# Issuing four narrow adaLN gate projections ahead of the nine wide projections of a transformer block, instead of between and behind them

### What is the reference?

```python
shift, scale, gate = jnp.split(s_lat @ w_mod[layer] + b_mod[layer], 3, axis=-1)
shift_c, scale_c, gate_c = jnp.split(s_ctx @ w_mod[layer] + b_mod[layer], 3, axis=-1)
x_in = x * (1.0 + scale[:, None, :]) + shift[:, None, :]
c_in = h_ctx * (1.0 + scale_c) + shift_c
...
p = h @ w_in            # 256 latent and 256 context rows, 2048 deep
...
x = _post_norm(x, gate[:, None, :] * y, ln_g[layer], ln_b[layer])
```

### Which lines change?

The gate jobs stand first in the list.

Before, the list was five wide jobs, then four pairs of a wide job and a gate job, so that the stage ended with a gate job. Now it is the four gate jobs and then the nine wide jobs. The same list orders the loads of the store, so the six quarters loaded ahead of the stage are now the first six of the sixteen gate quarters. No other job changes.

```diff
-        a_and_gate = a_first[:5] + [x for pair in zip(a_first[5:], gate_jobs) for x in pair] + a_first[9:]
-        a_and_gate += gate_jobs[len(a_first[5:]):]
-        jobs = a_and_gate + lat_jobs + a_gate
+        jobs = gate_jobs + a_first + lat_jobs + a_gate
...
-        project(nc, "gemm_a", store, lambda k, tb: cond[:, 0, k, :] if tb == "gate" else xt(512)(k, tb), a_and_gate, mods_beside)
+        project(nc, "gemm_a", store, lambda k, tb: cond[:, 0, k, :] if tb == "gate" else xt(512)(k, tb), gate_jobs + a_first, mods_beside)
```

### What did one profiled run look like?

The page is one execution under the profiler, slowest core; times in us unless marked ns, Lnnn a source line. Parts: engine busy times, 40 slices in busy tenths (PEclk is TensorE's granted clock), DMA queues, the critical chain, the costliest instruction groups (busy, mean ns, idle before and its releaser), DMA issues. The chain is left out here.

```text
span 4239.1 us, 59498 instructions
## 1 busy us (share of the span) xinstructions
PE 3862.0 (91%) x25261; PEld 1968.5 (46%) x25261; DVE 1502.7 (35%) x2700; ACT 656.7 (15%) x1346; POOL 554.2 (13%) x802
## 2 busy tenths in 40 slices
PE   8899996899769999888999999888988999899998
PEld 1354443345334444444444444443436667665443
DVE  0499994462122200532100024234533333332311
ACT  0100001103410000231110000233431112111000
POOL 0011101102000000110000011441112232221100
PEclk9999998999879999998999999999999999999999
DMA  8778986753464555525555487547763333334562
GB/s 296 287 287 298 348 303 239 271 204 98 173 240 169 174 168 182 174 80 221 185 168 168 145 324 281 171 139 247 237 215 97 105 100 99 101 93 146 203 227 100
DMA packets 357965, 822.68 MB, mean 194 GB/s; under 512 B 25492, under 2 KB 61612, under 8 KB 350772
## 3 DMA queue, kind: packets, MB, share of 16 engines
q1 hardware_dynamic: 256988, 485.10, 34.7%
q0 software_dynamic: 72544, 275.55, 18.1%
q10 hardware_dynamic: 28172, 58.27, 3.6%
HBM read 698.02 MB, written 120.82 MB: 193 GB/s over the span
## 5 line engine op out<-in xcount | busy, mean ns | idle before, releaser
L1051 PE MATMUL gemm_a_g_ps<-store_w,turned 128*128 128x512 f32 (+1 forms) x1152 | 454.8, 557 | 2.4 <-PEq L205 2.4
L828 DVE SCALAR_TENSOR_TENSOR pmods_acc<-pmods_w,cond,pmods_acc 128x512 f32<-128x512 f32 x600 | 424.1, 748 | 23.9 <-issue 0.9
L1051 PE MATMUL out_c_g_ps<-store_w,turned 128*128 128x512 f32 (+1 forms) x1024 | 399.3, 552 | 0.0
L1051 PEld LDWEIGHTS gemm_a_g_ps<-store_w,turned 128*128 128x128 f32 x1152 | 208.5, 190 | 248.2 <-issue 248.2
L2285 PE MATMUL scan_g_ps<-store_w,turned 64*64 64x512 f32 x2048 | 300.4, 623 | 21.4 <-PEq L1421 14.0
L1051 PEld LDWEIGHTS out_c_g_ps<-store_w,turned 128*128 128x128 f32 x1024 | 184.5, 190 | 213.8 <-issue 213.8
L1051 PE MATMUL att_a_g_ps<-store_w,turned 128*128 128x512 f32 x512 | 238.1, 598 | 13.8 <-PEq L3074 10.0
L1051 PE MATMUL gemm_hq_g_ps<-store_w,turned 128*128 128x512 f32 x512 | 222.1, 597 | 7.3 <-PEq L3074 7.3
L1051 PE MATMUL out_a_g_ps<-store_w,turned 128*128 128x512 f32 x512 | 220.3, 592 | 1.1 <-PEq L205 1.1
L1051 PE MATMUL out_a_g_ps<-store_w,turned_c 128*128 128x512 f32 x512 | 220.2, 592 | 0.0
L1051 PE MATMUL feat_g_ps<-store_w,turned 128*128 128x512 f32 x384 | 181.9, 622 | 21.7 <-ACT feat_stage L1668 13.6
(11 more groups left out here) (437 smaller groups left out, 4971.5 us busy)
## 6 DMA issues: line engine op xcount, KB each, us to landing
store_w<-in_w_in SPq DMA_DIRECT2D x160, 1024.0 KB, 5.5
pmods_w<-in_w_mod POOLq DMA_DIRECT2D x40, 2048.0 KB, 11.9
store_w<-in_a_w_in SPq DMA_DIRECT2D x48, 1024.0 KB, 9.0
store_w<-in_c_w_in SPq DMA_DIRECT2D x48, 1024.0 KB, 5.1
mods_w<-in_w_mod SPq DMA_DIRECT2D x32, 1024.0 KB, 9.4
store_w<-in_a_w_out SPq DMA_DIRECT2D x32, 1024.0 KB, 5.0
s_feat<-feat_o POOLq DMA_DIRECT2D x16, 1536.0 KB, 8.8
store_w<-in_w_branch SPq DMA_DIRECT2D x48, 512.0 KB, 3.6
```

The costliest lines, as they stand in the source:

```text
L828: v.scalar_tensor_tensor(a, src, x, a, ALU.mult, ALU.add)
L1051: mm = pe.matmul(to, lhs, self.store.slot[i % self.store.NS][:, k, :width], start=first, stop=last)
```

### How long did it take before?

| what | value |
|---|---|
| median of 3 runs (lowest to highest) | 4244.11 us (4241.15 to 4244.31) |
| profiled execution: its time, span in the profile | 4241.15 us, 4239.1 us |
| TensorE busy, share of the span | 3862.0 us, 91% |
| VectorE, ScalarE, GpSimd busy | 1502.7, 656.7, 554.2 us |
| `pmods` loads on GpSimd's queue | 40 of 2048 KB |
| `store_w` loads from `a_w_in` on SyncE's queue | 48 of 1024 KB in the program |

### What did the forecast say?

TensorE, waiting for gate quarters, was to close the stage instead of VectorE, at 678 instead of 650.2 us: 28 us later, less 2 us of idle time. 4244 + 26 = 4270 us, between 4254 and 4281.

### What happened to the run time?

The kernel now needs 1.3% more time.

The changed kernel takes 4298.67 us (median of 4 runs, 4289.09 to 4306.84) against 4244.21 us before: ratio 1.0128, interval 1.0103 to 1.0152. It is 54.5 us slower; 26 us were forecast. The profiled execution has a span of 4299.8 us against 4239.1.

The account below looks back on a forecast made before the run.

Parts of the forecast that it names:

- 9 us of slack: Kernel before, this stage: TensorE ends at 635.26 us, VectorE's last modulation at about 644.0, so TensorE has some 9 us spare.
- the term for the ten quarters: Head of the stage: ten gate quarters (10.5 MB) land beside modulation loads at some 195 GB/s, taking 54 us.
- the half: DMA engines at the stage's head: both queues share 386 GB/s about evenly, some 195 GB/s for the quarters.
- TensorE's own 21 us of gate matmuls: Head of the stage: four gate jobs of 5.31 us each, set against 54 us plus some 5 us of loading.
- The total of 386 GB/s: DMA engines, kernel before: with both queues full they moved 386 GB/s together.
- The strongest way to no change: SyncE's queue gets say 350 GB/s; ten quarters land in 30 us, stage ends at 653, time 4247 us; same: chance 0.09.
- The clock: TensorE's wide jobs: about 2 us added for a clock that falls while TensorE waits.
- a shorter idle time of TensorE: Before the next stage: TensorE idles less, 2 us taken off the 28 us.

### Why the direction was right and the size was half of what was measured

**The main cause.** With four gate jobs at the head of the list TensorE finds six quarters of 1024 KB loaded, uses them in 8 us, and then waits for ten more. Their loads share the DMA engines with the loads of the modulations that VectorE works on, of which 8.4 MB are queued at the start of the stage, and at first they landed only every 8.1 us. TensorE's wide jobs started at 248.1 us of the span instead of 159.7, and the stage behind started at 707.2 instead of 650.2. Those 57 us are the loss; the median rose by 54.5 us. Held back until the gate jobs were done, the modulation loads left the engines to the gate weights: a quarter every 2.7 us and wide jobs at 195.9 us. So it was the contention, and not the gate weights' own load.

**The prediction placed the wait rightly.** It said that in the kernel before VectorE's modulations and not TensorE closed the stage, with 9 us of slack; that ten quarters would have to land beside the modulation loads; and that TensorE would then close it. All of this is in the trace: the wide jobs took 454.2 us (forecast 454.3), and the next stage began 4.9 us after them (forecast 4).

**The step that failed was the term for the ten quarters.** It was 54 us for the ten and 5 more for the first wide quarter, from 386 GB/s in total, halved because "the two queues shared them about evenly". Those 59 us were 86.8 in the trace, from 161.37 to 248.14. The total was right (387 GB/s measured), the half was not: SyncE's queue got 2.56 of 7.74 MB between 172 and 192 us. The start of the wide jobs was put at 218 us and came at 248.1, 28 us by this term and 1.7 because the stage began later. This accounts for the stage's end at 707 instead of 678, and for a median of 4298.67 us, above the upper end of the forecast range, 4281. TensorE's own 21 us of gate matmuls vanished in the wait, as forecast.

**Why the half was wrong.** It was taken from 60 us in which SyncE's queue moved 9.0 MB and GpSimd's 11.6. That is what each queue asked for in that time: GpSimd issued five loads of 2.1 MB and two stores of 0.5 MB in it, 11.5 MB, and SyncE eight quarters of 1.05 MB. It says nothing about the division when both always have work. The same counts held the clue: 4519 packets for 9.0 MB are 2.0 KB each, 2942 packets for 11.6 MB are 3.9 KB each. And within those 60 us there are stretches in which both queues had work, for one from 460 to 468 us of the kernel before (packets, MB, share of 16 engines; q0 is GpSimd's queue, q1 SyncE's):

```profile
q0 software_dynamic: 524, 2.08, 67.0%
q1 hardware_dynamic: 522, 1.04, 35.3%
```

So the division of 1 to 2 could be read before the change. After it, the two queues again moved equal numbers of packets while both were full (1293 and 1292 in 20 us), and the bytes went 1 to 2. With the gate quarters loaded in rows of 4 KB, and four gate jobs still first, the packets were 1012 and 1011, the bytes 3.92 and 4.01 MB, a gate quarter came every 5.5 us and the wide jobs started at 229.2 us. The Trainium skill has turns of this kind in "DMA: Bandwidth & Descriptors", section "Queues, rings and completion order": each DMA engine takes turns between the queues that have work, "at *packet* granularity". Both runs agree, if the packets that the profile counts are those turns: the counts are equal to within one.

The total of 386 GB/s was read from 170 to 184 us, where SyncE's queue was not full either: between 172 and 192 us it moved 1.14 of 7.72 MB. It held all the same, as the total hardly depended on the mixture: 385 GB/s with SyncE's queue alone, 387 with two bytes in three on GpSimd's.

**The strongest way to no change did not come about.** It gave SyncE's queue most of the bandwidth (wide jobs ending at 649). The queue did reach 385 GB/s, but only when the modulation loads were held back; beside them it got a third while both queues were full.

**The cost has a threshold and is not a share for each job moved.** With one gate job ahead, the six quarters loaded ahead cover it and half of a wide job: the ratio to the kernel before is 1.0001 (0.9985 to 1.0017), with no wait. With two ahead, three quarters are waited for, about 8.1 us apart, and the next stage starts 13.9 us later, ratio 1.0033 (1.0009 to 1.0057). With four, it is ten gate quarters and the first wide one, and 57 us.

**Holding the modulation loads back is no repair.** Without them until the four gate jobs are done, the wide jobs start 52 us earlier than in the changed kernel, but VectorE begins the modulations at 208.8 us instead of 169.2 and needs 475 us for them, as before; the next stage starts at 689.9 us instead of 650.2, and the time is still 1.0087 of that of the kernel before. Two chains of nearly equal length run side by side here, and either can be made the longer.

**The clock played next to no part.** The forecast gave 2 us to it. TensorE's granted clock was 0.50 to 0.77 in the stretches of 10 us in which it waited for gate quarters, that is 1.2 GHz in part of the time instead of 2.4, and a quarter's eight matmul records took 3.57 us; in the kernel that held the modulation loads back, at a granted clock of 1.00, they took 1.88. But most of these had a wait for the next load behind them that hid the difference; only the last stood right before the wide jobs, where it can have cost at most 1.7 us. The wide jobs took 454.2 us, as long as before. Another 2 us were taken off for a shorter idle time of TensorE at the head of the next stage; that time fell from 13.2 to 12.6 us, by 0.6. What stays open is a few microseconds: the profiled span grew by 60.7 us, 3.6 more than the stage's end, in stages that the change doesn't touch, and the medians by 54.5.

### What carries over to other kernels?

A job that reads 1 MB for 1.3 us of matmul should stand between jobs that read 1 MB for 14 us. At the head of a stage it finds only what was loaded ahead, so count the quarters beyond that. To divide a bandwidth between queues, look for a stretch, even a short one, in which both always have work, and look at the packets and their sizes, not at the bytes of an average in which a queue asked for less than it could have got. Where a side chain on another engine has about the length of the main one, ask of each change which of the two it delays.

### What was not expected of the hardware?

Two queues with work always waiting moved the same number of packets: 1292 and 1293 in 20 us with four gate jobs first, 1295 and 1292 with two, 1011 and 1012 with the gate quarters in rows of 4 KB, and 524 and 522 in 8 us of the kernel before. So the size of its packets set a load's share, and on SyncE's queue the row length set that size: a third of 387 GB/s in 2 KB rows, half of 398 GB/s in 4 KB rows. The modulation loads have rows of 2 KB in memory too, and yet GpSimd's queue carried them in packets of 4.0 KB; why is not shown by any run here.
